# Gated recurrence: masked scores laid out query by query, turned keys copied by ScalarE

## The diff under test

The product of scores and masks is written to SBUF query by query, with the levels of one query next to each other, where before the levels lay one after another, 128 queries each; the sum over the levels then reads neighbouring elements. The copy of the turned keys goes from VectorE to ScalarE, between two copies that ScalarE makes of the projection's parts.

```diff
-            for u in range(2, 6):
+            for u in range(2, 5):
                 take(u)
+            act.wait_ge(s["turned"], 1)
+            nc.scalar.copy(T.kt[:], bank(T, 6, NP_).rearrange("p (t k) -> p t k", t=TILES)
+                           ).then_inc(s["keys_ready"], 1)
+            take(5)
             act_square(nc, act, T, s)
...
-                nc.vector.tensor_tensor(masked[:, 0:n * P], T.ps[:, b * BANK:b * BANK + n * P],
-                                        T.general[:, C_MSK:C_MSK + n * P], ALU.mult).then_inc(s["masked_"], 1)
+                by_query = masked[:, 0:n * P].rearrange("p (i m) -> p i m", m=n)
+                nc.vector.tensor_tensor(by_query.rearrange("p i m -> p m i"),
+                                        T.ps[:, b * BANK:b * BANK + n * P].rearrange("p (m i) -> p m i", m=n),
+                                        T.general[:, C_MSK:C_MSK + n * P].rearrange("p (m i) -> p m i", m=n),
+                                        ALU.mult).then_inc(s["masked_"], 1)
                 dve.wait_ge(s["masked_"], t + 1)
-                link(nc.vector.tensor_reduce(tile(T.sc, t), masked[:, 0:n * P].rearrange("p (m i) -> p i m", m=n),
-                                             AX_X, ALU.add))
+                link(nc.vector.tensor_reduce(tile(T.sc, t), by_query, AX_X, ALU.add))
                 dve.sem_inc(s["sc_ready"], 1)
-            dve.wait_ge(s["turned"], 1)
-            nc.vector.tensor_copy(T.kt[:], bank(T, 6, NP_).rearrange("p (t k) -> p t k", t=TILES)
-                                  ).then_inc(s["keys_ready"], 1)
```

## What the kernel has to compute

```python
def gla_chunked(q, k, v, log_f, s0):
    """S_t = diag(f_t) S_{t-1} + k_t^T v_t ; o_t = S_t^T q_t with per-channel log decay log_f (B,T,H,dk)."""
    def step(s, inp):
        qi, ki, vi, fi = inp
        cum = jnp.cumsum(fi, axis=2)
        rel = cum[:, :, :, None, :] - cum[:, :, None, :, :]
        rel = jnp.exp(jnp.where(incl[:, :, None], rel, -jnp.inf))
        scores = jnp.einsum('bhik,bhjk,bhijk->bhij', qi, ki, rel)
        o = jnp.einsum('bhij,bhjv->bhiv', scores, vi) + jnp.einsum('bhik,bhkv->bhiv', qi * jnp.exp(cum), s)
        last = cum[:, :, -1:, :]
        s_new = jnp.exp(last[:, :, 0, :, None]) * s + jnp.einsum('bhjk,bhjv->bhkv', ki * jnp.exp(last - cum), vi)
        return s_new, o
```

## Where the time went without the edit

| what | value |
|---|---|
| profiled execution: time, span | 6679.22 us, 6677.6 us |
| TensorE, VectorE, ScalarE busy (whole span) | 94%, 54%, 32% |
| TensorE before line 163 waits for the last masked tile (line 715), 8 times | 12.4 us |
| TensorE before line 379 waits for the copied keys (line 722), 8 times | 6.4 us |
| copy of the turned keys by VectorE (line 722), each of 8 | 825 ns |
| granted clock, gated recurrence of the first head, 134.6 to 148.7 us | 1.00 |
| the same stage, 148.7 to 150.8 us | 0.93 |
| the same stage, 150.8 to 166.1 us (state products and outputs) | 0.50 |
| the same stage, 166.1 to 172.5 us (next projection) | 0.62 |
| retention of the first head, 88 to 101 us (its state products and outputs) | 1.00 |

### One profiled run, no edit

One profiled execution on the slowest core, in us unless ns is written; L12 is line 12 of the kernel. 1 busy time (PEld: TensorE's weight loads), 2 busy tenths in 40 slices (PEclk: granted clock), 3 DMA queues, 4 the chain that ended last, 5 costly groups with the idle time before them and its releaser, 6 DMA issues. The chain is left out here.

```text
span 6677.6 us, 109268 instructions
## 1 busy us (share of the span) xinstructions
PE 6245.7 (94%) x42728; PEld 5850.2 (88%) x42728; DVE 3590.4 (54%) x6661; ACT 2141.7 (32%) x3178; POOL 0.7 (0%) x6
## 2 busy tenths in 40 slices
PE   8999988979999989999989999889799999899999
PEld 6777768979999989999967777689799999799999
DVE  3444343337788865555434443433377888655554
ACT  2333323222234442222223333232222344322222
POOL 0000000000000000000000000000000000000000
PEclk9999979989999999999989999799899999999999
DMA  2212212224346655454322122122243466654443
GB/s 102 66 49 76 72 34 76 75 98 120 116 129 186 188 191 187 166 180 166 134 92 69 49 72 72 34 76 75 100 122 117 131 181 188 199 181 169 178 165 137
DMA packets 494389, 804.29 MB, mean 120 GB/s; under 512 B 81652, under 2 KB 302836, under 8 KB 475892
## 3 DMA queue, kind: packets, MB, share of 16 engines
q1 hardware_dynamic: 494116, 800.67, 37.4%
HBM read 616.20 MB, written 186.72 MB: 120 GB/s over the span
## 5 line engine op out<-in xcount | busy, mean ns | idle before, releaser
L1652 PE MATMUL ps<-xh,wh 128*128 128x288 f32 x4608 | 1375.9, 299 | 44.3 <-DVE wl L1868 44.3
L1652 PE MATMUL ps<-xl,wh 128*128 128x288 f32 x4608 | 1361.5, 295 | 0.0
L1652 PE MATMUL ps<-xh,wl 128*128 128x288 f32 x4608 | 1356.6, 294 | 0.0
L2068 PE MATMUL ps<-gh,vh 128*128 128x320 f32 (+1 forms) x4096 | 894.8, 300 | 73.8 <-DVE vl L2133 73.8
L1652 PEld LDWEIGHTS ps<-xh,wh 128*128 128x128 f32 x4608 | 866.5, 188 | 47.5 <-DVE wl L1868 45.2
L2068 PE MATMUL ps<-gl,vh 128*128 128x320 f32 (+1 forms) x4096 | 884.2, 297 | 0.0
L2068 PE MATMUL ps<-gh,vl 128*128 128x320 f32 (+1 forms) x4096 | 884.1, 297 | 0.0
L1652 PEld LDWEIGHTS ps<-xh,wl 128*128 128x128 f32 x4608 | 867.8, 188 | 0.0
L1652 PEld LDWEIGHTS ps<-xl,wh 128*128 128x128 f32 x4608 | 866.5, 188 | 0.0
L2133 DVE TENSOR_TENSOR vl<-vr,vh 128x512 fp32r<-128x512 f32 x512 | 353.4, 691 | 689.6 <-ACT vh L2088 689.5
L2068 PEld LDWEIGHTS ps<-gh,vh 128*128 128x128 f32 x4096 | 634.1, 191 | 86.5 <-issue 74.9
(11 more groups left out here) (383 smaller groups left out, 9146.1 us busy)
## 6 DMA issues: line engine op xcount, KB each, us to landing
raw<-in_u SPq DMA_DIRECT2D x256, 512.0 KB, 4.0
vr<-in_v SPq DMA_DIRECT2D x512, 256.0 KB, 2.8
activated<-go SPq DMA_DIRECT2D x256, 288.0 KB, 4.3
coefficients<-wt SPq DMA_DIRECT2D x36, 2048.0 KB, 9.3
gb<-activated SPq DMA_DIRECT2D x64, 1152.0 KB, 5.7
wb<-coefficients SPq DMA_DIRECT2D x64, 1152.0 KB, 8.0
wr<-in_w_cm SPq DMA_DIRECT2D x104, 512.0 KB, 4.4
wm<-in_w_merge SPq DMA_DIRECT2D x32, 768.0 KB, 4.2
```

The source lines that it names most:

```text
L1652: last = nc.tensor.matmul(out, wp[:, slot, k, :], xp[:, k, cols], start=(k == 0 and wp is T.wh and xp is T.xh), stop=(k == KD - 1 and wp i ...
L2068: last = nc.tensor.matmul(out, vp[:, x % 4, m * P:(m + 1) * P], gp[:, row, col:col + size], start=begins, stop=False, skip_group_check=True)
```

## Forecast, written ahead of the run

VectorE was taken to set the pace in the gated recurrence, with TensorE waiting and then losing clock. Eight passes, each saving 1.3 us of start and 9.5 us of clock, give 86 us: likeliest 6592 us, range 6572 to 6668.

## On the chip

Run time stayed within half a per cent, down by 0.23%.

The changed kernel takes 6664.07 us (median of 10 runs, 6652.46 to 6670.78) where the kernel before takes 6677.36 us beside it (10 runs, 6666.04 to 6689.79). The ratio is 0.9977 with a 95% interval of 0.9967 to 0.9987: faster by about 0.23%, 15 us of 6677. The profiled execution took 6659.1 us, its span is 6657.5 us (before: 6679.22 and 6677.6).

The account below looks back on a forecast made before the run.

Parts of the forecast that it names:

- The two stops: Gated recurrence, each head pass: TensorE waits 1.47 us for the last masked tile, 0.81 us for copied keys; 18.8 us over eight.
- 8 x (1.3 + 9.5) us: Eight recurrence passes, each saving 1.3 us by earlier state products and 9.5 us by keeping full clock: 86 us.
- The sum reading neighbours at about 1200 ns: VectorE's sum over score tiles in the recurrence: contiguous reads were to take about 1200 ns instead of 1918.
- The masking with writes 32 bytes apart: VectorE's masking of score tiles in the recurrence: strided writes were to raise it from 1225 ns to 1.6 to 1.9 us.
- The clock holds in most passes after the change: Recurrence, state products through outputs: the shorter TensorE wait was to keep granted clock at 1.00, about 8 instead of 15.3 us.
- the 86 us that the sum gave: Total saving forecast over the eight recurrence passes, from the earlier start and the kept clock.
- a clock that falls anyway: Case where the shorter wait does not keep the recurrence's clock at full: 9 to 19 us of gain remain.
- The way to a slower kernel: A strided masking write of about 2.7 us delays the keys 2 us per pass, ending at 6693 us; slower: 0.05.

## Looking back

### Why the prediction was right on the direction and wrong on the size

The main cause of the measured gain is TensorE's clock: the copy of the turned keys by ScalarE takes away the second of two stops ahead of the state products, and with it the long falls to half clock. Of 16 traced passes of the recurrence with both stops left as they were six fell for long, of 24 with the whole change none, whether its remaining stop or the attention's were filled or not. With the copy alone all eight passes took 36.6 us, and the kernel 6654.83 us for 6672.48 (ratio 0.9969). Nine products that nobody reads, put into the two stops of the kernel before, brought 0.9976, as much as the whole change with 0.9977. The new layout of the masked scores brings nothing by itself: alone it made the kernel slower, 1.003.

Point by point:

- **The two stops, read as 1.47 and 0.81 us in each pass (the first was 1.84 in the last pass of a layer), lie on the path and lower the clock: right in kind.** With both filled by unread products the four products for the samples took 1.98 us where they took 3.78, and no pass was long any more (37.7 to 38.1 us).
- **"8 x (1.3 + 9.5) us", the step that failed: a fall of the clock worth 9.5 us was counted in each of eight passes and occurred in four.** In the profiled execution of the kernel before the passes take 47.1, 37.7, 37.7, 47.6 us in either layer. 9.4 to 9.9 us for a long fall was the right size, 38.6 us in all, where 76 had been counted. The rows that the price was read from are of the first pass, in which the clock happened to fall; in an execution of a kernel that differs only in later stages it held there (37.7 us). One row of the kernel before would have warned, in the groups by form (count | busy us, mean ns):

```profile
L387 PE MATMUL ps<-vx,kt 64*128 64x512 f32 x96 | 58.3, 736 | 0.0
```

  These are the sample products of three mixers, four in each pass. At full clock one takes 1.98 / 4 = 0.495 us, 96 of them 47.5. The 10.8 us above that are 24 products at half clock, at 0.45 us more each; eight falling passes would have needed 32. Even the 24 are not all of the recurrence: by the timeline four of these six groups are, and two belong to another mixer, at the last head of each layer.
- **The sum reading neighbours at about 1200 ns: right, it took 1220.** The masking with writes 32 bytes apart was put at 1.6 to 1.9 us and took 2.02, and that of the last tile 1058 ns for 691. So the state products started 0.3 us earlier in the first pass, not 1.3: a pass in which the clock held went from 37.7 to 37.4 us. Without the new layout it went to 36.6.
- **The clock holds in most passes after the change: half right.** TensorE's stop for the last masked tile grew to 2.23 us in one piece. No long fall was left, but four passes had a short one and took 39.0 us for 37.4. Of the 86 us that the sum gave, 38.6 for four long falls and 8 x 0.3 for the earlier start, less 6.4 for the short falls, leave the 34.6 us by which the recurrence got shorter.
- **Missing from the sum: other stages, put at nothing.** By the profiled executions the recurrence gained 34.6 us, and attention, retention and the output projection lost 14.4, 3.6 and 1.8; the rest gained 5.3 by difference; the span is 20.1 us shorter, the median of the times 13.3. In the attention the clock fell earlier, so that 32 products with the cache took 6.51 for 4.45 us in the first head. It went the same way whatever kept the clock in the recurrence: with the copy alone 47.3 us were won there and the time fell by 17.7, with the stops filled 37.8 and 13.5.

That the attention must lose what the recurrence wins is not shown. With unread products in the attention's own stops, the attention of the changed kernel took 363 us for 379 in the trace, but the time fell by no more (0.9977 to 0.9966) than the same filling took off the kernel before (0.9982), where the attention stayed at 364 us. There two passes of the recurrence ran long instead of four, though the edit did not touch them, and one that no longer did comes ahead of any attention. What decides in which stage, and in which execution, the clock falls is left open.

That the measured 13 to 15 us lie within the 9 to 19 us that the prediction left for a clock that falls anyway, and 6664 us within its range, is luck: that case was 1.1 us or more of earlier start in each pass, which was 0.3. What arrived is what other stages left of the clock won back in the recurrence.

The way to a slower kernel that the prediction named, a strided write of 2.7 us, did not occur; at 2.02 us the layout came out nearly even on VectorE, 3244 ns for 3143 in a tile.

### What to carry to other kernels

Before a fall of the clock is multiplied by the number of passes, count in how many it happens: the busy time of one group of equal products, against its time at full clock, gives a bound, and the timeline of that group, pass by pass, the number. It is the number of one execution; in another of the same code it can be a different one. A stride that is moved from the read of a sum to the write of the operation before it is not removed; here it cost 0.80 us and saved 0.70. And where TensorE stands still for a microsecond or two, filling the stop with unread products tells in one run what the clock costs there, but only the time of the whole kernel tells what of it remains.

### What the runs showed of the hardware

- Stops of 1.45 to 1.47 and 0.8 us with some products between them let the clock fall for a long stretch in two passes of a traced execution and not in four others. One stop of 1.46 us did it in no pass of eight, one of 2.23 us, in the changed kernel, for about 3 us in four of eight. The state products and outputs that follow kept the clock at 1.00 in every traced pass in which it was there when they began.
- The same code lets the clock fall in one execution and not in another: the first pass of the recurrence took 47.1 us in the kernel before and 37.7 in a kernel that differs from it only in stages that come later, with stops of 1.47 and 0.81 us in the one and 1.45 and 0.80 in the other. So the length of a stop alone does not decide it.
- A VectorE instruction that multiplies 1024 elements in each partition took 2024 ns with its results written 32 bytes apart, for 1225 side by side; with 512 elements written 16 bytes apart it took 1058 for 691: 0.78 and 0.72 ns more for each element. With 320 elements written 8 bytes apart it took 493 ns, as at the other steps of the decay's levels (492). The Trainium skill, Advanced Engine Details and Errata, Memory Cachelines, says that SBUF has lines of 16 bytes and wants at least two hits on a line for full speed. The trace agrees: a write at 8 bytes' step hits each line twice and costs nothing, and at 16 and 32 bytes, one hit on a line, it costs the 0.72 and 0.78 ns.
- ScalarE copied the 128x640 keys from PSUM in 692 ns, VectorE in 825.
